# Weight ring of 14 slots, key blocks moved earlier, and the indexer's keys projected in transposed form

## The chip, the cores and the metric

The kernel runs on the 8 cores of one Trainium2 chip. Each of the four pairs of cores computes 64 of the 256 tokens; within a pair, each core writes one half of the 2048 output columns. The cores don't talk to each other. The metric is the device time of the slowest core in microseconds, median over runs.

## What is computed

One decoder layer in float32 with two attention mixers side by side. Cut to what matters here:

```python
h = _rms(x, norm_g)
proj = h @ w_in
(nq, nkc, nvc, nks, nvs, nkw, nvw, ng, nz,
 dq, dk, dv, iq, ik, iw, dz, mg_nsa, mg_dsa) = jnp.split(proj, split_points, axis=-1)
# NSA: compressed, selected and window branches; DSA: the indexer picks keys
score = einsum('bqhs,bqh->bqs', relu(einsum('bqhd,bsd->bqhs', iq, ik)), iw)
_, idx = lax.top_k(score, topk)             # S // 4 keys per query
y = sigmoid(mg_nsa) * (o_nsa @ w_up_nsa) + sigmoid(mg_dsa) * (o_dsa @ w_up_dsa)
x = x + y @ w_out
x = x + (p @ w_ple_proj) * sigmoid(_rms(x, ple_norm_g) @ w_ple_gate)
```

The key and value projections are needed for all 256 tokens on every core, the others for the core's own 64 tokens only.

## The kernel before

All weights are streamed once from memory by SyncE, in chunks of 128 x 2048 floats (1 MB), into a ring of `RING` = 12 slots (96 KB of each partition). From chunk 2 on, two chunks make one transfer of 2 MB. The table `BLOCKS` (L64) sets the order of the blocks and so that of the stream: small, iq, nq, nz, kc, mg0, ks, c1, c2, dq, dk, dz, kw, mg1 to mg3, un0 to ud1, out0, out1, ple, ga, gb. SyncE's loop (L293 to L299) issues a transfer as soon as the slots that it overwrites have been used, which TensorE reports on the semaphore `chunk_used`:

```python
if c + n > RING:
    sp.wait_ge(chunk_used, c + n - RING)
```

Every engine runs an order written by hand, and they meet at semaphores. TensorE has two kinds of blocks:

- `own` (L879): projections of the 64 own tokens, in full float32. A block of 8 chunks has 32 matmuls of 64 weight columns and 512 moving columns (L886), the two halves of the output in the two halves of the array; each matmul leaves two records in the trace. iq, nq, nz, mg0, dq, dz, mg1 to mg3 are such blocks, and so are those behind them.
- `every` (L894): keys and values for all 256 tokens. The four blocks kc, ks, dk, kw have 4 chunks each. ScalarE rounds a chunk to `w_hi` (L426, two buffers), VectorE forms the remainder in place in the ring, `w_lo` (L721), and TensorE makes three products per tile (L905 to L907), 24 matmuls a chunk.

c1 and c2 are the compression's first layers (`compress`, L912, 4 chunks each). Small steps are hooked into the `own` blocks after a chunk: transposes (`turn`, L925), the indexer's rounds (L961), the attention of four heads inside mg1 to mg3.

The block small, the first chunk, holds among others the 64 columns of the indexer's keys, ik. Before, TensorE multiplies h for each half of the tokens with them (L941, 32 matmuls, first all 16 pieces of the contraction for one half of the tokens, then for the other), ScalarE scales the result by the row's norm into `ik2` in four activations (L468), and TensorE transposes it during nq (L976) into `ikT`, which the indexer's rounds read.

## Time and profile before

| | us |
|---|---|
| median of 3 runs | 446.62 (446.52 to 447.32) |
| the profiled execution, device time | 445.9 |
| its span, first to last instruction, slowest core (4) | 444.1 |
| spans of the eight cores | 441.4 to 444.1 |
| TensorE matmul busy | 379.9 |
| VectorE busy | 111.5 |
| ScalarE busy | 87.5 |

The page gives the busy time of each engine, then slices of the span, the queues, the chain that ended last, the costliest groups of instructions, and the transfers with the time from issue to landing. A matmul's end is modelled, so TensorE's busy share is not its load at full speed. The stretches in the rows below give their bounds and length, then for PE, PEld, DVE, ACT and POOL busy us and (x) the number of instructions, then TensorE's granted clock (1.00 is 2.4 GHz), the busy share of the 16 DMA engines and their rate. "DMA to landing" is the time from the issue of a transfer to the last of its 16 completion counts.

### The profile page before, as it was taken

The numbers are of one execution on the slowest core, as the hardware profiler recorded it, in microseconds if no ns is written. First come the engines' busy times: TensorE is split into PE (matmuls) and PEld (weight loads), VectorE is DVE, ScalarE is ACT, GpSimd is POOL, SyncE is SP. The second block draws the span as 40 slices with busy tenths as digits, with TensorE's granted clock in tenths as the row PEclk, the third lists the DMA queues.
The fourth block names the chain that finished last, engine by engine and source line by source line (L and its number), as shares of the span: only waits on it lengthen the run. The fifth ranks groups of instructions, "written<-read, shape, count | busy, mean of one in ns | idle before, by whom it ended". The sixth has DMA issues, their size and how long they took to land.

```text
span 444.1 us, 4620 instructions; the slowest of 8 cores (441.4 to 444.1 us)
## 1 busy us (share of the span) xinstructions
PE 379.9 (86%) x1965; PEld 193.1 (43%) x1965; DVE 111.5 (25%) x231; ACT 87.5 (20%) x151; POOL 20.7 (5%) x49
## 2 busy tenths in 40 slices
PE   0599998659999998689999999999999777776775
PEld 0594332127835873137835863444343212222223
DVE  2924204724204310025214313221310101010101
ACT  2803111014132311124215313123310000000000
POOL 3001001000023001001010001000000000000010
PEclk9999898999898899989899899999998989899999
DMA  7999999999999999999999999999999999999995
GB/s 209 334 342 325 334 342 340 336 336 344 336 334 348 323 331 332 344 342 338 349 341 350 344 341 348 344 345 342 342 338 344 347 339 347 342 344 339 324 333 176
DMA packets 12581, 147.55 MB, mean 332 GB/s; under 512 B 1552, under 2 KB 1936, under 8 KB 3856
## 3 DMA queue, kind: packets, MB, share of 16 engines
q1 hardware_dynamic: 12048, 146.84, 97.4%
q10 hardware_dynamic: 512, 0.42, 0.4%
q8 instruction: 15, 0.25, 0.2%
q14 instruction: 6, 0.05, 0.0%
HBM read 146.99 MB, written 0.26 MB: 332 GB/s over the span
## 4 chain that ended last, share of the span: by engine, by line
PE 51%; DMA 35%; DVE 6%; issue 4%; ACT 3%; POOL 0%; DVEq 0%; ACTq 0%
DMA ring<-in_w_stream 28%; PE acc L886 23%; PE acc L905 7%; PE acc L907 6%; PE acc L906 6%; DMA ring<-in_w_gate 6%; PE acc L941 2%; DMA vec<-in_vec 2%; PE aux_s L1058 2%; PE acc L921 2%; ACT prob L542 1%; DVE x_own L603 1%; DVE w_lo L721 1%; ACT w_hi L426 1%; PE aux_t L956 1%
## 5 line engine op out<-in xcount | busy, mean ns | idle before, releaser
L886 PE MATMUL acc<-ring,h_own 128*64 128x512 f32 x576 | 141.2, 633 | 13.5 <-DMA ring<-in_w_stream 13.5
L886 PEld LDWEIGHTS acc<-ring,h_own 128*64 128x64 f32 x576 | 39.4, 143 | 92.6 <-issue 73.4
L905 PE MATMUL acc<-w_hi,hT_hi 128*128 128x512 f32 x128 | 53.4, 417 | 4.8 <-DVE w_lo L721 4.8
L721 DVE TENSOR_TENSOR w_lo<-ring,w_hi 128x2048 fp32r<-128x2048 f32 x16 | 36.9, 2306 | 73.7 <-ACT w_hi L426 73.7
L907 PE MATMUL acc<-w_lo,hT_hi 128*128 128x512 f32 x128 | 52.7, 412 | 0.0
L906 PE MATMUL acc<-w_hi,hT_lo 128*128 128x512 f32 x128 | 52.7, 412 | 0.0
L426 ACT ACTIVATE w_hi<-ring 128x2048 fp32r<-128x2048 f32 x16 | 30.7, 1916 | 54.4 <-PE acc L907 29.5
L886 PE MATMUL acc<-ring,yT 128*64 128x512 f32 x128 | 30.9, 624 | 12.1 <-DMA ring<-in_w_stream 12.1
L886 PE MATMUL acc<-ring,oT 128*64 128x512 f32 x128 | 32.4, 659 | 5.8 <-DMA ring<-in_w_stream 5.8
L905 PEld LDWEIGHTS acc<-w_hi,hT_hi 128*128 128x128 f32 x128 | 25.9, 202 | 14.4 <-issue 7.7
L907 PEld LDWEIGHTS acc<-w_lo,hT_hi 128*128 128x128 f32 x128 | 25.9, 202 | 5.4
L906 PEld LDWEIGHTS acc<-w_hi,hT_lo 128*128 128x128 f32 x128 | 26.0, 203 | 5.2
L941 PE MATMUL acc<-ring,hT 128*128 128x64 f32 x64 | 14.2, 423 | 16.1 <-DMA ring<-in_w_small 15.9
L886 PEld LDWEIGHTS acc<-ring,yT 128*64 128x64 f32 x128 | 8.8, 143 | 31.4 <-DMA ring<-in_w_stream 16.6
L886 PE MATMUL acc<-ring,x2T 128*64 128x384 f32 (+1 forms) x128 | 16.2, 387 | 7.1 <-DMA ring<-in_w_gate 7.0
L886 PEld LDWEIGHTS acc<-ring,oT 128*64 128x64 f32 x128 | 9.6, 150 | 27.6 <-issue 18.3
L941 PEld LDWEIGHTS acc<-ring,hT 128*128 128x128 f32 x64 | 13.8, 332 | 16.3 <-DMA ring<-in_w_small 15.9
L886 PEld LDWEIGHTS acc<-ring,x2T 128*64 128x64 f32 x128 | 7.5, 136 | 15.4 <-DMA ring<-in_w_gate 7.5
L817 DVE SCALAR_TENSOR_TENSOR mg_t<-mg_t,acc 128x512 f32<-128x512 f32 x4 | 2.8, 688 | 38.2 <-PE acc L886 38.2
L828 DVE TENSOR_SCALAR x<-acc 128x512 f32<-128x512 f32 x2 | 1.4, 692 | 35.4 <-PE acc L886 35.4
L371 POOL TENSOR_TENSOR xf<-kvT,vec 128x240 f32<-128x240 f32 x8 | 7.5, 975 | 54.2 <-ACT kvT L404 54.2
L404 ACT ACTIVATE yT<-aux_t 128x512 f32<-128x512 f32 x2 | 1.2, 597 | 43.8 <-PE aux_t L930 43.8
(192 smaller groups left out, 245.9 us busy)
## 6 DMA issues: line engine op xcount, KB each, us to landing
ring<-in_w_stream SPq DMA_DIRECT2D x63, 2048.0 KB, 23.9
ring<-in_w_gate SPq DMA_DIRECT2D x8, 768.0 KB, 29.2
hT<-in_x_t SPq DMA_DIRECT2D x2, 1024.0 KB, 9.3
ring<-in_w_stream SPq DMA_DIRECT2D x2, 1024.0 KB, 24.2
ring<-in_w_gate SPq DMA_DIRECT2D x3, 512.0 KB, 25.1
ring<-in_w_ple SPq DMA_DIRECT2D x1, 1024.0 KB, 32.4
ring<-in_w_small SPq DMA_DIRECT2D x1, 832.0 KB, 14.2
ring<-in_w_gate SPq DMA_DIRECT2D x2, 256.0 KB, 21.8
```

What stands on the lines that cost most here:

```text
L371: g.tensor_tensor(xf[:, kv, l0:l0 + CSTR, grp * NC:(grp + 1) * NC], view[:, :, half:half + NC], vec[:, at:at + CSTR].unsqueeze(2).to_broad ...
L426: s.activation(w_hi[:, i % HI, :], ring[:, c % RING, :], ACT.Copy).then_inc(w_rounded, 1)
L542: s.activation(prob[:, br, :], prob[:, br, :], ACT.Exp, bias=neg_mx[:, br:br + 1], accum_out=rowsum[:, br + 1 if br < 2 else 3:br + 2 if b ...
L603: v.scalar_tensor_tensor(out=x_own[:, kts, :], in0=src, scalar=one, in1=x_own[:, kts, :], op0=ALU.mult, op1=ALU.add).then_inc(x_picked if ...
L721: v.tensor_tensor(w_lo[:, slot, :], ring[:, slot, :], w_hi[:, i % HI, :].bitcast(F32), ALU.subtract).then_inc(w_split, 1)
L886: e = mm.matmul(o[half * OWN:(half + 1) * OWN, 0:width], src[:, kt, :], w[:, (2 * k + half) * width:(2 * k + half + 1) * width], start=(kt ...
L905: mm.matmul(o[t][:, :], high, w_hi[:, i % HI, cols], start=(kt == 0), stop=False)
L906: mm.matmul(o[t][:, :], low, w_hi[:, i % HI, cols], start=False, stop=False)
L907: e = mm.matmul(o[t][:, :], high, w_lo[:, slot, cols], start=False, stop=(kt == KD - 1))
L921: e = mm.matmul(o[tile * NBP:(tile + 1) * NBP, 0:HID], xf[:, kv, pos, :], w[:, k * HID:(k + 1) * HID], start=(pos < 4), stop=(pos >= CLEN ...
L941: mm.matmul(o[:, t * ID:(t + 1) * ID], hT[:, kt, t * P:(t + 1) * P], w[:, kt * SMALL:kt * SMALL + ID], start=(kt == 0), stop=(kt == KD - 1))
L1058: e = mm.matmul(aux[b][half * OWN:(half + 1) * OWN, out_cols], stationary[:, half * OWN:(half + 1) * OWN], moving[half], start=starts[0], ...
```

## The change

- `RING` goes from 12 to 14. Room in each partition comes from the scratch area of dynamic DMAs, set to 2048 bytes in the call that creates the program, and from two tiles that go: `ik2`, and `hth`, which now lies in `junk`. `w_lo` becomes one tensor for each slot, at the same addresses.
- The blocks are ordered small, iq, nq, kc, nz, ks, c1, mg0, dk, c2, dq, dz, kw; from mg1 on nothing moves. On TensorE, ScalarE, VectorE and GpSimd the steps of each block move with it, and so do the hooks.
- The indexer's keys are projected with the 64 weight columns as the stationary operand and h as the moving one, so that they come out transposed, twice over the partitions. The row's norm, which is then a column's, is brought by a product of ones with two diagonal blocks of it (VectorE, L643 ff. of the new kernel; one matmul in nq), and VectorE multiplies.
- Waits change with the order: `hth` in `junk` waits for the sums of ks and dk, q's norm of dq for the transposes out of `junk`.

SyncE's 13 rows, as the program is built, are the same before and after. The diff (lines that only declare tiles or semaphores left out):

```diff
--- before
+++ after
@@ -61,8 +61,8 @@
-BLOCKS = [("small", 1), ("iq", 8), ("nq", 8), ("nz", 8), ("kc", 4), ("mg0", 8), ("ks", 4), ("c1", 4), ("c2", 4),
-          ("dq", 8), ("dk", 4), ("dz", 8), ("kw", 4), ("mg1", 8), ("mg2", 8), ("mg3", 8),
+BLOCKS = [("small", 1), ("iq", 8), ("nq", 8), ("kc", 4), ("nz", 8), ("ks", 4), ("c1", 4), ("mg0", 8),
+          ("dk", 4), ("c2", 4), ("dq", 8), ("dz", 8), ("kw", 4), ("mg1", 8), ("mg2", 8), ("mg3", 8),
...
@@ -70,7 +70,7 @@
-RING = 12
+RING = 14
...
@@ -100,7 +100,7 @@
-T_SS, T_IQ, T_NQ, T_KC, T_KS, T_DQ, T_DK, T_KW, T_ATT, T_Y, T_X = 1, 2, 3, 4, 5, 6, 7, 8, 9, 17, 19
+T_SS, T_IQ, T_NQ, T_KC, T_KS, T_DK, T_DQ, T_KW, T_ATT, T_Y, T_X = 1, 2, 3, 4, 5, 6, 7, 8, 9, 17, 19
...
@@ -127,7 +127,7 @@
-        w_lo = sb("w_lo", [P, RING, CHUNK], None, F32R)
+        w_lo = [sb(f"w_lo{n}", [P, CHUNK], None, F32R) for n in range(RING)]
...
@@ -219,6 +219,7 @@
+        hth = junk[0:NBP, :].rearrange("p (a n) -> p a n", a=2)
...
@@ -372,13 +372,13 @@
+            k_root(DSA, "dk")
...
-            k_root(DSA, "dk")
...
@@ -463,12 +463,8 @@
-            for t in range(TT):
-                for d in range(2):
-                    s.activation(ik2[:, t, d, :], acc[b][:, t * ID:(t + 1) * ID], ACT.Copy, scale=rstd[:, t:t + 1]).then_inc(small_step, 1)
-            s.activation(small_own[:, :], acc[b][:, TT * ID:TT * ID + SMALL_OWN], ACT.Copy,
-                         scale=rstd[:, TT:TT + 1]).then_inc(acc_out[b], 1)
-            act.wait_ge(acc_out[b], 1)
+            s.activation(small_own[:, :], acc[b][:, T:T + SMALL_OWN], ACT.Copy, scale=rstd[:, TT:TT + 1]).then_inc(small_ready, 1)
+            act.wait_ge(small_ready, 1)
...
@@ -476,7 +472,7 @@
-            turned(BS0, S0_IK, ikT[:, :], aux[BS0][:, 0:T])
+            turned(BS0, S0_IK, key_rstd[:, :], aux[BS0][:, 0:T])
...
@@ -487,47 +483,47 @@
+            high_parts("kc", (0, 1))
...
+            high_parts("kc", (2, 3))
...
-            high_parts("kc", (0, 1))
-            gate_path(0, "nz")
-            high_parts("kc", (2, 3))
             for t in range(TT):
...
+            gate_path(0, "nz")
...
-            high_parts("ks", (0, 1))
+            high_parts("ks", range(KEY_CHUNKS))
+            keys_out(SLC, "ks")
+            block_out("c1", [(hid4[:, 0, :], 0, HID, None)], 0, 1.0)
+            keys_turned(SLC, T_KS)
+            high_parts("dk", (0, 1))
...
-            high_parts("ks", (2, 3))
-            keys_out(SLC, "ks")
-            for kv in range(2):
-                block_out(("c1", "c2")[kv], [(hid4[:, kv, :], 0, HID, None)], 0, 1.0)
-            keys_turned(SLC, T_KS)
+            high_parts("dk", (2, 3))
+            keys_out(DSA, "dk")
+            block_out("c2", [(hid4[:, 1, :], 0, HID, None)], 0, 1.0)
+            keys_turned(DSA, T_DK)
...
+            act.wait_ge(k_ss, 2)
...
-            high_parts("dk", (0, 1))
...
-            high_parts("dk", (2, 3))
...
-            keys_out(DSA, "dk")
-            keys_turned(DSA, T_DK)
...
@@ -647,6 +643,11 @@
+            dve.wait_ge(rstd_ready, 2)
+            dve.wait_ge(drained[BT], T_SS)
+            for t in range(TT):
+                v.tensor_scalar(ssx_junk[:, t * P:(t + 1) * P], ident[:, :], rstd[:, t:t + 1], None, ALU.mult).then_inc(diag_ready, 1)
...
@@ -660,6 +661,11 @@
+            b = bank_of("small")
+            dve.wait_ge(small_ready, 1)
+            dve.wait_ge(drained[BS0], S0_IK)
+            v.tensor_tensor(ikT[:, :], acc[b][:, 0:T], key_rstd[:, :], ALU.mult).then_inc(acc_out[b], 1)
...
@@ -680,7 +686,8 @@
-                    dve.wait_ge(k_ss, 1)
+                    dve.wait_ge(k_ss, 2)
+                    dve.wait_ge(filled[BO], O_HIDT)
...
@@ -696,7 +703,7 @@
-                dve.wait_ge(q_ss, 2 if turn else 1)
+                dve.wait_ge(q_ss, 2 if turn == 2 else 1)
...
@@ -718,10 +725,12 @@
-                    v.tensor_tensor(w_lo[:, slot, :], ring[:, slot, :], w_hi[:, i % HI, :].bitcast(F32),
+                    v.tensor_tensor(w_lo[slot][:, :], ring[:, slot, :], w_hi[:, i % HI, :].bitcast(F32),
...
+            low_parts("kc", (0, 1))
...
+            low_parts("kc", (2, 3))
...
@@ -738,11 +747,11 @@
-            low_parts("kc", (0, 1))
...
-            low_parts("kc", (2, 3))
...
+            low_parts("dk", range(KEY_CHUNKS))
+            k_normed(DSA, "dk")
...
@@ -752,10 +761,7 @@
-            low_parts("dk", (0, 1))
...
-            low_parts("dk", (2, 3))
-            k_normed(DSA, "dk")
...
@@ -904,7 +910,7 @@
-                            e = mm.matmul(o[t][:, :], high, w_lo[:, slot, cols], start=False, stop=(kt == KD - 1))
+                            e = mm.matmul(o[t][:, :], high, w_lo[slot][:, cols], start=False, stop=(kt == KD - 1))
...
@@ -934,18 +940,17 @@
-            for t in range(TT):
-                for kt in range(KD):
-                    if t == 0:
-                        pe.wait_ge(h_ready, kt + 1)
-                    mm.matmul(o[:, t * ID:(t + 1) * ID], hT[:, kt, t * P:(t + 1) * P], w[:, kt * SMALL:kt * SMALL + ID],
+            for kt in range(KD):
+                pe.wait_ge(h_ready, kt + 1)
+                for half in range(2):
+                    mm.matmul(o[half * OWN:(half + 1) * OWN, 0:T], w[:, kt * SMALL:kt * SMALL + ID], hT[:, kt, :],
...
-                    e = mm.matmul(o[half * OWN:(half + 1) * OWN, TT * ID:TT * ID + SMALL_OWN], h_own[:, kt, :],
+                    e = mm.matmul(o[half * OWN:(half + 1) * OWN, T:T + SMALL_OWN], h_own[:, kt, :],
...
@@ -960,7 +965,7 @@
-                pe.wait_ge(drained[BS0], S0_IK)
+                pe.wait_ge(acc_out[bank_of("small")], 1)
                 for e in range(2):
...
@@ -972,8 +977,9 @@
-                    pe.wait_ge(small_step, 2 * TT)
-                    turn(BS0, S0_IK, [ik2[:, t, :, :].rearrange("p a d -> p (a d)") for t in range(TT)])
+                    pe.wait_ge(diag_ready, TT)
+                    bank_free(BS0, S0_IK)
+                    mm.matmul(aux[BS0][:, 0:T], ones[:, :], ssx_junk[:, :], start=True, stop=True).then_inc(filled[BS0], 1)
...
@@ -983,7 +989,7 @@
-            def during_nz(i):
+            def during_kc(i):
...
@@ -993,10 +999,9 @@
-            own("nz", h_own, KD, during_nz)
-            every("kc")
...
-            def during_mg0(i):
+            every("kc", during_kc)
...
+            def during_nz(i):
...
@@ -1004,18 +1009,21 @@
-            own("mg0", h_own, KD, during_mg0)
+            own("nz", h_own, KD, during_nz)
...
-            compress(1, "c2")
...
+            own("mg0", h_own, KD, lambda i: keys_turned("ks", T_KS) if i == 1 else None)
+            every("dk")
+            compress(1, "c2")
...
-                    keys_turned("ks", T_KS)
+                    keys_turned("dk", T_DK)
...
@@ -1040,7 +1048,7 @@
-            def during_dk(i):
+            def during_dz(i):
...
@@ -1048,8 +1056,7 @@
-            every("dk", during_dk)
-            own("dz", h_own, KD, lambda i: keys_turned("dk", T_DK) if i == 4 else None)
+            own("dz", h_own, KD, during_dz)
...
@@ -1244,7 +1251,7 @@
-    nc = bacc.Bacc("TRN2", target_bir_lowering=False, num_devices=CORES)
+    nc = bacc.Bacc("TRN2", target_bir_lowering=False, num_devices=CORES, dynamic_dma_scratch_size=2048)
```

TensorE from the start to the first key block, as built before:

```order
L941 MATMUL acc<-ring,hT 128x64 x32
L948 MATMUL acc<-ring,h_own 64x20 x32
L956 MATMUL aux_t<-sq_sum,ones 128x256 x4
L886 MATMUL acc<-ring,h_own 64x512 x44
L930 MATMUL aux_s<-ident,ik 128x128 x2
L930 MATMUL aux_t<-ident,iq 128x128 x4
L886 MATMUL acc<-ring,h_own 64x512 x8
L969 MATMUL aux_s<-ikT,iqT 64x256 x8
...
L991 MATMUL aux_o<-score,fold 128x256
...
L886 MATMUL acc<-ring,h_own 64x512 x16
L905 MATMUL acc<-w_hi,hT_hi 128x512
```

and after:

```order
L946 MATMUL acc<-hT,ring 64x256 x32
L953 MATMUL acc<-ring,h_own 64x20 x32
L961 MATMUL aux_t<-sq_sum,ones 128x256 x4
L892 MATMUL acc<-ring,h_own 64x512 x44
L982 MATMUL aux_s<-ssx_junk,ones 128x256
L936 MATMUL aux_t<-ident,iq 128x128 x4
L892 MATMUL acc<-ring,h_own 64x512 x8
L974 MATMUL aux_s<-ikT,iqT 64x256 x8
...
L892 MATMUL acc<-ring,h_own 64x512 x4
L911 MATMUL acc<-w_hi,hT_hi 128x512
L912 MATMUL acc<-w_hi,hT_lo 128x512
```

The projection of the indexer's keys (first row) now has 256 moving columns and h as its moving operand, the transpose of `ik` is gone for one matmul of ones, and the first key block follows nq directly; the fold matmul (L991) now stands inside it.

TensorE around the compression blocks, before; the row with 64 is c1 and c2, the transpose of `k_nat` that of ks:

```order
L921 MATMUL acc<-ring,xf 32x256 x64
L886 MATMUL acc<-ring,h_own 64x512 x4
L930 MATMUL aux_t<-ident,k_nat 128x128 x4
L886 MATMUL acc<-ring,h_own 64x512 x4
L1025 MATMUL aux_o<-hid,fold 32x512
L886 MATMUL acc<-ring,h_own 64x512 x8
```

and after, where the first piece is c1 with the start of mg0, and the second c2 with the start of dq:

```order
L927 MATMUL acc<-ring,xf 32x256 x32
L892 MATMUL acc<-ring,h_own 64x512 x8
L936 MATMUL aux_t<-ident,k_nat 128x128 x4
L892 MATMUL acc<-ring,h_own 64x512 x24
...
L927 MATMUL acc<-ring,xf 32x256 x32
L892 MATMUL acc<-ring,h_own 64x512 x4
L936 MATMUL aux_t<-ident,k_nat 128x128 x4
L892 MATMUL acc<-ring,h_own 64x512 x4
L1033 MATMUL aux_o<-hid,fold 32x512
L892 MATMUL acc<-ring,h_own 64x512 x8
```

The transpose of ks' keys moved from behind c1 and c2 into mg0, two chunks behind c1; that of dk's keys (the second one) stands one chunk behind c2.

VectorE from the end of the selection of keys on, before (L721 are the low parts of key blocks, L702 to L706 the norm of keys, L685 to L689 that of q):

```order
L739 TENSOR_TENSOR dist_dsa<-dist_dsa,dist 128x256
L721 TENSOR_TENSOR w_lo<-ring,w_hi 128x2048 x2
L713 SCALAR_TENSOR_TENSOR z_gate<-z_gate,z_raw 128x512
L721 TENSOR_TENSOR w_lo<-ring,w_hi 128x2048 x6
L702 TENSOR_TENSOR junk<-k_nat 128x512
L704 TENSOR_REDUCE ssk<-junk 128x4
L706 TENSOR_TENSOR k_nat<-k_nat,rk 128x512
...
L721 TENSOR_TENSOR w_lo<-ring,w_hi 128x2048 x2
L685 TENSOR_TENSOR junk<-q_nat 128x512
L687 TENSOR_REDUCE ssq<-junk 128x4
L689 TENSOR_TENSOR q_nat<-q_nat,rq 128x512
```

and after, from the norm of nq on:

```order
L694 TENSOR_REDUCE ssq<-junk 128x4
L696 TENSOR_TENSOR q_nat<-q_nat,rq 128x512
L728 TENSOR_TENSOR w_lo<-ring,w_hi 128x2048 x2
L737 TENSOR_TENSOR work<-aux_o,ahead 128x256
...
L748 TENSOR_TENSOR dist_dsa<-dist_dsa,dist 128x256
L720 SCALAR_TENSOR_TENSOR z_gate<-z_gate,z_raw 128x512
L728 TENSOR_TENSOR w_lo<-ring,w_hi 128x2048 x4
L709 TENSOR_TENSOR junk<-k_nat 128x512
L711 TENSOR_REDUCE ssk<-junk 128x4
L713 TENSOR_TENSOR k_nat<-k_nat,rk 128x512
L728 TENSOR_TENSOR w_lo<-ring,w_hi 128x2048 x4
```

The low parts of kc stand ahead of the selection (MAX and MATCH_REPLACE rows) instead of behind it, and those of dk and the norm of dk's keys ahead of the norm of dq.

## Rows read from the trace of the kernel before

**Rows 1.** the page's head, and its table of queues:

```profile
span 444.1 us, 4620 instructions; the slowest of 8 cores (441.4 to 444.1 us)
...
q1 hardware_dynamic: 12048, 146.84, 97.4%
...
HBM read 146.99 MB, written 0.26 MB: 332 GB/s over the span
```

**Rows 2.** spans and granted clock of the cores:

```profile
core 0: 442.6 us, clock 0.903
...
core 4: 444.1 us, clock 0.940
```

**Rows 3.** core 4 by stretches of 40 us; columns as told above:

```profile
20.00:60.00 40.00, 39.73 (x210) 22.96 (x210) 13.17 (x29) 7.74 (x17) 1.49 (x3) 0.95 1.00 334
...
140.00:180.00 40.00, 38.07 (x252) 25.65 (x252) 8.94 (x6) 8.60 (x13) 1.21 (x2) 0.91 0.99 330
...
260.00:300.00 40.00, 39.61 (x237) 17.80 (x237) 9.58 (x41) 9.65 (x32) 1.20 (x2) 0.96 1.00 343
...
340.00:380.00 40.00, 31.23 (x144) 10.06 (x142) 3.45 (x5) 1.19 (x2) 0.00 (x0) 0.93 1.00 344
```

**Rows 4.** core 0 by the same stretches, columns as above:

```profile
140.00:180.00 40.00, 40.00 (x254) 26.34 (x252) 7.35 (x6) 8.08 (x12) 1.21 (x2) 0.86 1.00 342
...
260.00:300.00 40.00, 39.80 (x231) 18.32 (x230) 9.59 (x41) 9.12 (x30) 1.20 (x2) 0.91 0.99 336
```

**Rows 5.** waits of SyncE's queue: total us, times, longest:

```profile
SPq L299 <- PE acc L886: 285.9, 60, 33.4
SPq L299 <- PE acc L907: 84.9, 8, 12.5
```

**Rows 6.** the ring's transfers issued on core 0 in 250:300:

```profile
DMA to landing us min/median/max: 10.7/14.1/15.4
```

**Rows 7.** the same of core 4 in 340:378:

```profile
DMA to landing us min/median/max: 28.8/31.4/32.9
```

**Rows 8.** the same of core 4 in 120:180:

```profile
DMA to landing us min/median/max: 17.3/23.3/33.3
```

**Rows 9.** the same of core 0 in 120:180:

```profile
DMA to landing us min/median/max: 13.5/20.3/29.6
```

**Rows 10.** chain that ended last, its first third: start, length, what:

```profile
21.51 8.79 PE acc L941 x40
...
37.56 22.03 PE acc L886 x88
...
65.02 3.68 PE acc L886 x16
...
105.32 0.50 PE acc L905
```

**Rows 11.** the same chain, its end:

```profile
413.90 24.61 DMA ring<-in_w_gate
438.56 1.99 PE acc L886 x32
```

**Rows 12.** core 4 by blocks: both compressions, kw, then mg1 to mg3:

```profile
163.70:170.50 6.80, 6.80 (x121) 4.00 (x124) 2.07 (x3) 1.95 (x5) 1.21 (x2) 0.92 0.98 345
...
239.60:263.90 24.30, 24.30 (x98) 19.85 (x100) 7.40 (x4) 5.10 (x4) 0.00 (x0) 0.87 0.98 344
263.90:327.70 63.80, 63.05 (x402) 26.79 (x404) 17.00 (x79) 16.74 (x57) 1.20 (x2) 0.96 1.00 342
```

**Rows 13.** TensorE in order of time, late in nq and nz:

```profile
63.91 1.11 PE L969 MATMUL aux_s<-ikT,iqT 64*64 64x256 f32 x16
...
88.87 3.65 PE L886 MATMUL acc<-ring,h_own 128*64 128x512 f32 x16 [2.22 <-DMA ring<-in_w_stream]
```

**Rows 14.** the chain in 262:270: kw's keys and their norm:

```profile
263.96 0.47 ACT k_nat L414
...
268.43 0.69 DVE k_nat L706
```

More of the change, by code:

```diff
@@ L153, in build @@
         k_gain = sb("k_gain", [P, 4])
-        ik2 = sb("ik2", [P, TT, 2, ID])
+        key_rstd = sb("key_rstd", [P, T])
         small_own = sb("small_own", [P, SMALL_OWN])
@@ L233, in build @@
             hz = sb("hz", [NBP, 2, HID], early)
-            hth = sb("hth", [NBP, 2, HID], early)
         kT = sb("kT", [P, 3, GROUPS, T])
@@ L255, in build @@
             sem(n) for n in ("x_step", "x_picked", "sq_ready", "sq_summed", "ssx_step", "rstd_ready", "h_ready", "own_ready"))
-        mask_step, gain_ready, small_step, ng_ready, gates_step = (
-            sem(n) for n in ("mask_step", "gain_ready", "small_step", "ng_ready", "gates_step"))
+        mask_step, gain_ready, small_ready, diag_ready, ng_ready, gates_step = (
+            sem(n) for n in ("mask_step", "gain_ready", "small_ready", "diag_ready", "ng_ready", "gates_step"))
         iq_ready, scored, masked, topk_step, dsa_step = (
```

## The prediction

> **What bounds the kernel now.** I read the page's head and its table of queues first. Between its first and last instruction each core brings 146.99 MB in from memory, and the packets of queue q1, the one SyncE feeds, keep the 16 DMA engines occupied for 97.4% of the span [rows 1]. TensorE is called busy for 86% on the same page, so the second view is the table by stretches, to see whether the transfers are even at full speed when TensorE is behind. They are: on core 4, the slowest [rows 2], the DMA share is 0.99 to 1.00 and the rate 330 to 344 GB/s, in the stretches in which TensorE has no gap as well as in those where it idles a fifth of the time [rows 3]. 147 MB at 342 GB/s are 430 us, which is nearly all of the span.
>
> Third, the waits of the transfers' own queue: SyncE waits 285.9 us for L886 and 84.9 us for L907 to release slots [rows 5]. That looks as if TensorE held the transfers back. It does not, because what SyncE then issues stands behind others: a 2 MB transfer takes 2.097 MB / 342 GB/s = 6.1 us of the stream, but from its issue to its landing pass 31.4 us (median) late in the program [rows 7] and 14.1 us even in the tightest stretch on core 0, 10.7 us at the least [rows 6]. So there are always between 1.7 and 5 transfers in flight, and the engines find work. This time from issue to landing is the **cover**: how much longer a slot could be held before the stream would stop.
>
> Last, the chain that ended last: from 413.90 on it is the last weights' transfer, until 438.51, then 1.99 us of L886 on the last tiles, an activation, two vector operations and the store [rows 11]. The end is set by a stream that never stops, and by a tail of 5.6 us behind it.
>
> **The change part by part.** The sum starts from the profiled execution's own time, 445.9 us (span 444.1 and 1.8 around it), 0.7 below the median of the runs, 446.6.
>
> *Bytes.* The list of transfers is the same (SyncE's 13 rows stand unchanged), and the blocks are only laid out in another order. 146.99 MB stay. 0 us.
>
> *Ring of 14.* A seventh pair is issued at the start ahead of any wait, and later each wait is for a slot released two chunks earlier. That adds one transfer in flight, 6.1 us, to the cover. Is anything there to be won? On core 0 the stretch 260:300, where the cover is at its least, moved 336 GB/s, against 342 in 140:180; on core 4, whose span ends last, the same stretch moved 343 [rows 3, 4]. The upper bound from core 0: 40 us x (1 - 336/342) = 0.7 us. But core 0 ends 1.5 us ahead of core 4 [rows 2], and core 4 has nothing to win there. I take 0 and keep 0.7 for the range.
>
> *The order of blocks.* The key blocks (kc, ks, dk, kw) are what TensorE is slow at: 24.3 us for the four chunks of kw, during which eight land (24.3/3.07) [rows 12]. An own block is eight chunks at 1.84 us (16 records, two chunks, take 3.68 us [rows 10]), 14.7 us, and 16 with the transposes in it, against 24.5 us of transfer; the two compression blocks take 6.8 us for eight chunks [rows 12]. So a key block puts TensorE back by 24.3 - 12.3 = 12 us, an own block lets it regain 8.5 us, a compression block 12.3 - 3.4 = 8.9 us. Before, starting level: dk +12, dz -8, kw +12 is a lag of 16 us as the attention begins. After: kc +12, nz -8, ks +12 (16), c1 -9, mg0 -8 (level), dk +12, c2 -9, dq -8, dz (level), kw +12. The greatest lag is again about 16 us, but now after ks, and only 12 us where the attention starts. With two more slots against the same lag, the least cover rises from 10.7 us to about 17 us. The stages behind (mg1 to mg3 with attention) take 63.8 us for 24 chunks, 74 us of transfer [rows 12], so TensorE is level with the stream well before the end, a few us sooner than before. All of this is hidden by the stream; 0 us. If there were no cover, a us of lag would cost a us.
>
> *Indexer's keys.* Removed: the 32 matmuls of L941, of which 8.79 us stand on the chain after the last piece of h is ready [rows 10], four activations and two transposes. Added: 32 matmuls with 64 columns of weights and 256 moving columns, which are not in the trace. Between 0.14 us each (1.11 us for the eight with 64x256 outputs, L969) and 0.23 us (half of an own matmul, 16 records or eight matmuls in 3.68 us [rows 10, 13]) that is 4.5 to 7.4 us. But now each group waits for its own piece of h, so all but the last pair run while ScalarE still scales h. I take the upper price, since the new ones load fresh weights each time as the own ones do; behind the last piece, about 0.5 us are left. TensorE reaches iq some 8 us sooner than at 37.56, and that is lost again at the latest in the next blocks, where it already waits 2.2 us for each pair of chunks [rows 10, 13]. Added too are one 128x256 matmul, two diagonal scalings and one product on VectorE, all within iq and nq. 0 us.
>
> *New waits.* TensorE now waits for dk's keys at the first chunk of dq, behind c2 alone (3.4 us) and one chunk (1.9 us). The chain it waits for took 263.96 to 269.12, 5.2 us [rows 14]. So at most 1 to 3 us of TensorE stall, with all of dq behind it; against 17 us of cover, 0 us. In kc, VectorE's first two low parts now stand ahead of the q norms, and the second two ahead of the selection of keys, which is wanted only at mg0. ScalarE's tanh into the shared tile waits for a VectorE sum that lies two blocks earlier. 0 us each. The tail is untouched.
>
> Sum: 445.9 + 0 = 445.9 on the profile's footing, 446.6 on that of the runs. I lean 0.2 us down for the 0.7 us of which a slowest core may see a part: **446.4**.
>
> **The rivals.**
>
> *The rate rises with the depth of the queue, or the slow stretches go.* On core 4 the stretches 20:60 and 140:180 moved 334 and 330 GB/s, where later ones moved 343 and 344 [rows 3]. At 344 they would be 1.2 and 1.6 us shorter: 446.6 - 2.8 = 443.8. For it: around the second of them its cover fell to 17.3 us [rows 8]. Against it: core 0 moved 342 in the same stretch with less cover, 13.5 us at the least [rows 4, 9], and with 31.4 us of cover core 4 moves 344, with little more than half of that 343 [rows 3, 6, 7]. So depth is not what made them slow; yet a different order of work beside the stream may. The Trainium skill (DMA: Bandwidth & Descriptors, Specifications) puts a core's share of memory bandwidth at about 358 GB/s; by that alone this stream would take 411 us where 430 are spent, an estimate. No row here reaches that rate over 40 us.
>
> *A new wait starves the ring.* The point from which it decides is the least cover, 17 us after the change: if TensorE stood longer than that in one place, with its release of slots, the stream would stop and could never make it up. The place would be dq's first chunk or the start of kc, where ScalarE and VectorE must split each chunk before TensorE can use it. At a stall of 20 us on top of the lag the price is 3 us: 449.6. Against it: the longest new chain is 5.2 us.
>
> *The slow stretches grow.* The mirror of the first: the heavier key blocks come earlier and closer together; if the loss of 140:180, 1.6 us, came once more on the slowest core, 448.2.
>
> *The change doesn't do what it says*, that is, the cover does not grow because TensorE lags more: the time stays, 446.6.
>
> **How the numbers follow.** About 0.2%, 0.9 us, is what a measurement of this kernel can tell from no change. The forecast with the last rival: 0.67, 445.7 to 447.5. Better rate: 0.21, from 443.8 to 445.7, mostly near the upper end. Starved ring: 0.04. Slow stretches grow: 0.08. Faster 0.21, same 0.67, slower 0.12. The range leaves out a third of the fast case and the dearest slow ones: 444.6 to 448.0.
>
> **What would show it.** The queue's share stays 97 to 98% and the rate 340 to 345 GB/s in every 40 us stretch; the times from issue to landing rise by about 6 us wherever TensorE lags, to 15 us or more at the least; SyncE's total wait is shifted, not removed. TensorE starts on kc at about 76 us instead of 105 [rows 10], and idles more in the later blocks. The chain of the end is again the gates' transfer and 1.99 us of L886's successor. Core 0's stretch 260:300 no longer moves less than its others. I would be wrong if the q1 share fell below 97% in a middle stretch (a starved ring), or if the same bytes at full share moved at another rate throughout.

## The result, and the profile after

The changed kernel takes 450.42 us (median of 9 runs, 447.59 to 451.94), beside 446.80 us for the kernel before in the same session (9 runs, 445.98 to 448.28). The ratio is 1.0065, with a 95% interval of 1.0044 to 1.0086: slower, by 3.6 us in the medians and 2.9 us by the ratio, under 1%. The forecast was 446.4 us and a range of 444.6 to 448.0. The time lies outside it. Here and below, runs in which one die ended over 1% later at a lower granted clock are left out of the ratios: three of the five with a ring of 10, and one each of two other versions.

The profiled execution of the changed kernel took 449.05 us. Its head, its queue of weights and its spans by core, which answer to [rows 1, 2]:

```profile
span 447.3 us, 4621 instructions; the slowest of 8 cores (442.2 to 447.3 us)
...
q1 hardware_dynamic: 12048, 146.84, 96.7%
HBM read 146.99 MB, written 0.26 MB: 329 GB/s over the span
```

```profile
core 0: 442.6 us, clock 0.901
...
core 4: 447.3 us, clock 0.911
...
core 6: 442.5 us, clock 0.961
core 7: 442.2 us, clock 0.961
```

The same bytes came in over a span 3.2 us longer, and the share of the queue fell from 97.4 to 96.7%, so the stream stood still somewhere. The table by stretches says where. First core 4, then core 6, of the changed kernel (columns as in [rows 3]: us, busy us of PE, PEld, DVE, ACT and POOL, then granted clock, DMA share, GB/s):

```profile
100.00:140.00 40.00, 34.42 (x130) 19.03 (x129) 9.63 (x12) 9.65 (x10) 5.39 (x8) 0.76 1.00 341
140.00:160.00 20.00, 20.00 (x125) 13.90 (x125) 4.36 (x4) 3.87 (x6) 1.21 (x2) 0.81 0.83 283
160.00:180.00 20.00, 20.00 (x78) 8.39 (x75) 4.49 (x2) 4.97 (x4) 0.00 (x0) 0.81 1.00 315
180.00:220.00 40.00, 40.00 (x231) 23.57 (x232) 7.90 (x9) 8.35 (x13) 1.92 (x4) 0.98 1.00 342
```

```profile
140.00:160.00 20.00, 20.00 (x141) 8.04 (x140) 4.36 (x4) 4.55 (x7) 1.21 (x2) 1.00 0.99 338
160.00:180.00 20.00, 19.37 (x85) 15.61 (x84) 6.88 (x3) 6.33 (x4) 0.00 (x0) 1.00 1.00 344
```

The kernel before, core 4, in the same two stretches:

```profile
140.00:160.00 20.00, 20.00 (x81) 16.56 (x80) 6.88 (x3) 4.54 (x4) 0.00 (x0) 0.86 0.99 322
160.00:180.00 20.00, 18.07 (x173) 9.09 (x173) 2.07 (x3) 4.06 (x9) 1.21 (x2) 0.95 0.99 338
```

Core 4 lost its time in 140 to 180 us: 283 and 315 GB/s, with a DMA share of 0.83 in the first. Against 342 GB/s, the rate of the stretch behind them, that is 20 x (1 - 283/342) + 20 x (1 - 315/342) = 5.0 us, where the kernel before lost 20 x (1 - 322/342) + 20 x (1 - 338/342) = 1.4 us. The difference, 3.6 us, is about the growth of the span. Later the rate is 342 again. A stream that is never idle elsewhere can't make up what it missed. In the second stretch the engines were busy throughout (1.00) and yet moved only 315 GB/s; why a stream that has just been short moves less is not shown. Core 6 lost almost nothing there, with the same program: its granted clock was 1.00 in these stretches, that of core 4 was 0.81.

The clock isn't all of it. Cores 0 to 5 all had 0.81 in both stretches, all had a DMA share of 0.81 to 0.93 in the first, and ended between 442.6 and 447.3 us. Core 0, which ended first of the six, moved more in the time that was left, beside core 1 of its pair at 289 GB/s; what shares the loss out between the cores stays open. Core 0's stretch:

```profile
140.00:160.00 20.00, 20.00 (x126) 12.13 (x127) 3.73 (x4) 2.54 (x7) 1.21 (x2) 0.81 0.93 345
```

What stood in the way is in the timeline of core 4 between the end of nz and the start of ks (start, length, engine, line, operation, and in brackets the idle time and its releaser):

```profile
120.27 0.70 PE L892 MATMUL acc<-ring,h_own 128*64 128x512 f32 x2
121.02 0.69 ACT L432 ACTIVATE z_raw<-acc,rstd 128x512 f32<-128x512 f32 x1 [10.08 <-PE acc L892]
121.60 0.68 ACT L433 ACTIVATE z_gate<-acc,half_rstd_x 128x512 f32<-128x512 f32 x1
122.17 3.71 ACT L426 ACTIVATE w_hi<-ring 128x2048 fp32r<-128x2048 f32 x2
...
124.12 4.49 DVE L728 TENSOR_TENSOR w_lo<-ring,w_hi 128x2048 fp32r<-128x2048 f32 x2 [1.03 <-ACT w_hi L426]
...
126.55 0.77 PE L911 MATMUL acc<-w_hi,hT_hi 128*128 128x512 f32 x1 [5.58 <-DVE w_lo L728]
```

ScalarE stood idle for 10.08 us, waiting in `gate_path(0, "nz")` for nz's last matmul. The rounding of ks' chunks (L426) is written behind it, though the chunks were in the ring: in a version below, which differs only there, VectorE splits them from 111.80 on. So when nz ends, TensorE needs w_lo of ks at once and must wait until two activations, a rounding and a subtraction have passed: 5.58 us with nothing to do. In the kernel before `gate_path(0, "nz")` stood between two halves of kc's rounding, so that kc's first chunks were split ahead of it, and the longest wait of TensorE for w_lo was 2.4 us. The waits by line, before and after, on core 4 (total us, times, longest):

```profile
PE acc L905 <- DVE w_lo L721: 4.8, 4, 2.4
```

```profile
PE acc L911 <- DVE w_lo L728: 10.1, 3, 5.6
```

Core 6 has the very same wait, but 10 us earlier, at 116.21:

```profile
116.21 0.76 PE L911 MATMUL acc<-w_hi,hT_hi 128*128 128x512 f32 x1 [5.58 <-DVE w_lo L728]
```

The Trainium skill (PSUM — Partial Sum Buffer, Engine vs sequencer instructions) says that the queues of ScalarE and VectorE are strictly first in, first out. The trace agrees: the rounding started at 122.17, 0.57 us behind the start of the second activation, not while ScalarE idled.

How far a transfer was from being late is in the times from issue to landing, of the changed kernel on core 4 and then on core 6, issues in 120 to 180 (they answer to [rows 8, 9]):

```profile
DMA to landing us min/median/max: 9.5/16.6/24.1
```

```profile
DMA to landing us min/median/max: 19.1/27.0/33.9
```

On core 6 the least time is 1.8 us above core 4's 17.3 before [rows 8], not the 6 us that were forecast for the two more slots. On core 4 it fell to 9.5 us. How near to empty that is can be read where a ring was empty: with the changed order and 12 slots (core 1 of a version below) nothing moved in 144 to 147 us, and the transfer issued at 147.3, with no other ahead of it, took 8.8 us:

```profile
144.00:147.00 3.00, 3.00 (x13) 2.52 (x12) 1.29 (x1) 0.00 (x0) 0.00 (x0) 0.81 0.00 0
```

```profile
DMA to landing us min/median/max: 8.8/8.8/8.8
```

So a least time of about 9 us means that a slot came free only when nearly nothing was left to bring in.

The start and the end, in the chain that ended last (first the start, then the end; they answer to [rows 10, 11]):

```profile
15.85 9.98 PE acc L946 x64
...
30.19 2.29 PE acc L892 x8
```

```profile
417.45 24.20 DMA ring<-in_w_gate
...
441.69 1.99 PE acc L892 x32
```

iq starts at 30.19 instead of 37.56, 7.4 us sooner, and the tail is what it was, some 5.6 us behind the last transfer.

### The profile page after: what moved, and what is told of

Same layout as the page of the kernel before. It is cut to its first block, busy times and chain, and to the rows that moved or that the text cites. A ratio compares the mean times of both kernels' runs of the same rounds, so it can differ in the third digit from the quotient of the medians.

```text
span 447.3 us, 4621 instructions; the slowest of 8 cores (442.2 to 447.3 us)
## 1 busy us (share of the span) xinstructions
PE 380.2 (85%) x1965; PEld 188.1 (42%) x1965; DVE 112.0 (25%) x234; ACT 86.3 (19%) x147; POOL 18.6 (4%) x49
## 3 DMA queue, kind: packets, MB, share of 16 engines
q1 hardware_dynamic: 12048, 146.84, 96.7%
## 4 chain that ended last, share of the span: by engine, by line
PE 49%; DMA 38%; issue 4%; DVE 4%; ACT 4%; POOL 0%; SPq 0%; DVEq 0%; ACTq 0%
DMA ring<-in_w_stream 29%; PE acc L892 18%; PE acc L911 8%; PE acc L913 7%; PE acc L912 7%; DMA ring<-in_w_gate 5%; DMA ring<-in_w_small 3%; PE acc L946 2%; PE acc L927 2%; DVE w_lo L728 2%; PE aux_s L1065 2%; ACT prob L538 1%; ACT w_hi L426 1%; PE aux_t L936 1%; PE aux_o L936 1%
## 5 line engine op out<-in xcount | busy, mean ns | idle before, releaser
L892 PE MATMUL acc<-ring,h_own 128*64 128x512 f32 x576 | 143.8, 646 | 4.7 <-DMA ring<-in_w_stream 4.7
L911 PE MATMUL acc<-w_hi,hT_hi 128*128 128x512 f32 x128 | 55.8, 436 | 10.1 <-DVE w_lo L728 10.1
L913 PE MATMUL acc<-w_lo,hT_hi 128*128 128x512 f32 x128 | 55.1, 430 | 0.0
L912 PE MATMUL acc<-w_hi,hT_lo 128*128 128x512 f32 x128 | 54.8, 428 | 0.0
L892 PE MATMUL acc<-ring,oT 128*64 128x512 f32 x128 | 32.2, 646 | 13.6 <-DMA ring<-in_w_stream 13.6
L426 ACT ACTIVATE w_hi<-ring 128x2048 fp32r<-128x2048 f32 x16 | 30.4, 1912 | 53.0 <-PE acc L913 37.3
L911 PEld LDWEIGHTS acc<-w_hi,hT_hi 128*128 128x128 f32 x128 | 27.4, 214 | 19.7 <-issue 14.0
L912 PEld LDWEIGHTS acc<-w_hi,hT_lo 128*128 128x128 f32 x128 | 27.6, 216 | 5.8
L913 PEld LDWEIGHTS acc<-w_lo,hT_hi 128*128 128x128 f32 x128 | 27.3, 214 | 5.9
L946 PE MATMUL acc<-hT,ring 128*64 128x256 f32 x64 | 10.0, 488 | 15.8 <-DMA ring<-in_w_small 15.8
L946 PEld LDWEIGHTS acc<-hT,ring 128*64 128x64 f32 x64 | 5.8, 179 | 19.6 <-DMA ring<-in_w_small 15.8
L709 DVE TENSOR_TENSOR junk<-k_nat 128x512 f32<-128x512 f32 x3 | 2.1, 693 | 26.8 <-ACT v_nat L414 26.8
```

The lines of the kernel that those rows point to most:

```text
L426: s.activation(w_hi[:, i % HI, :], ring[:, c % RING, :], ACT.Copy).then_inc(w_rounded, 1)
L892: e = mm.matmul(o[half * OWN:(half + 1) * OWN, 0:width], src[:, kt, :], w[:, (2 * k + half) * width:(2 * k + half + 1) * width], start=(kt ...
L911: mm.matmul(o[t][:, :], high, w_hi[:, i % HI, cols], start=(kt == 0), stop=False)
L912: mm.matmul(o[t][:, :], low, w_hi[:, i % HI, cols], start=False, stop=False)
L913: e = mm.matmul(o[t][:, :], high, w_lo[slot][:, cols], start=False, stop=(kt == KD - 1))
L946: mm.matmul(o[half * OWN:(half + 1) * OWN, 0:T], w[:, kt * SMALL:kt * SMALL + ID], hT[:, kt, :], start=(kt == 0), stop=(kt == KD - 1))
```

## The experiments

The theory: the 5.6 us that TensorE waits for w_lo at the start of ks come on top of its lag from the key blocks, and on cores with a granted clock of 0.81 the sum empties the ring. Rivals: the order of blocks alone (heavy key blocks closer together), the new projection or the other new waits, and the deeper ring itself. Ratios are each to the kernel before of the same session (medians 445.75, 445.35 and 445.76 us); the three sessions ran on different chips. In the cuts of code and views, `...` stands for lines left out.

**Ring of 14 alone.** The order and the projection of before, with the ring's edits of the change (scratch area, `w_lo` by slot, `hth` in `junk`):

```diff
-RING = 12
+RING = 14
...
-        w_lo = sb("w_lo", [P, RING, CHUNK], None, F32R)
+        w_lo = [sb(f"w_lo{n}", [P, CHUNK], None, F32R) for n in range(RING)]
...
-            hth = sb("hth", [NBP, 2, HID], early)
+        hth = junk[0:NBP, :].rearrange("p (a n) -> p a n", a=2)
...
```

> The kernel before with the ring of 14 alone (scratch area, w_lo by slot and hth in junk with it; the old order of blocks and the old projection of the indexer's keys). Theory A, that the new order lets the ring run dry behind ks: nothing is lost here, 446.0 to 447.0 us, the stretch 140:180 moves at least 338 GB/s on every core, and the least time from issue to landing after the start is about 6 us above the 10.7 of before. Rival B, that a ring of 14 (depth or place of the slots) slows the stream itself: 449 us or more, with a lower rate in all stretches.

Measured: 444.23 us, ratio 0.9960 (0.9945 to 0.9975), faster. Core 6 at a granted clock of 0.81:

```profile
160.00:180.00 20.00, 20.00 (x175) 11.40 (x173) 2.07 (x3) 3.03 (x7) 1.21 (x2) 0.81 0.99 343
```

The time is below the 446.0 us expected at the least: depth brings 1.5 to 1.8 us, so the deeper ring is not the loss. All eight cores had 0.81 in 120 to 180, and their least time from issue to landing there was 15.5 to 17.0 us, some 6 us above that of cores at 0.81 with 12 slots (table below).

**Ring and projection, old order.** As before this one, with the transposed projection of the keys:

```diff
-            for t in range(TT):
-                for kt in range(KD):
-                    if t == 0:
-                        pe.wait_ge(h_ready, kt + 1)
+            for kt in range(KD):
+                pe.wait_ge(h_ready, kt + 1)
+                for half in range(2):
...
```

> All of the change but the order of blocks: ring of 14 and the indexer's keys projected in transposed form, old order. Theory A: 446.0 to 447.0 us, as with the ring alone. Rival C, that the new projection costs (a different granted clock of TensorE from the start on, or a wait in nq): 449 us or more here and not with the ring alone.

Measured: 444.30 us, ratio 0.9968 (0.9954 to 0.9981), the same as without it, and again below what was expected. The projection costs and brings nothing.

**The changed kernel with a ring of 12.**

```diff
-RING = 14
+RING = 12
```

> The changed kernel with a ring of 12, thus new order and new projection. Theory A: the cover is one transfer, 6.1 us, smaller, so the stream stands still some 6 us longer on a core whose ring already ran dry: 454 to 457 us, and a share of the queue well under 1.00 in 140:180. Rival B: as fast as before or faster than the changed kernel, 446 to 450 us.

Measured: 454.61 us, ratio 1.0204 (1.0185 to 1.0222). Core 1, clock 0.81, and core 7, clock 1.00:

```profile
140.00:160.00 20.00, 20.00 (x126) 13.84 (x126) 4.37 (x4) 3.88 (x6) 1.21 (x2) 0.81 0.58 211
```

```profile
140.00:160.00 20.00, 20.00 (x142) 8.26 (x140) 4.17 (x4) 4.55 (x7) 1.21 (x2) 1.00 1.00 332
```

Two slots less, in the same stretch, deepen the hole: 211 GB/s here, 283 on core 4 of the changed kernel. It is a ring that runs empty.

**The wait taken out.** The changed kernel, with ks' first two chunks split ahead of nz's gate:

```diff
+            high_parts("ks", (0, 1))
             gate_path(0, "nz")
...
-            high_parts("ks", range(KEY_CHUNKS))
+            high_parts("ks", (2, 3))
...
+            low_parts("ks", (0, 1))
             z_gated(0, "nz")
-            low_parts("ks", range(KEY_CHUNKS))
+            low_parts("ks", (2, 3))
```

> The changed kernel, with the first two chunks of ks rounded (ScalarE) and split (VectorE) ahead of nz's gate instead of behind it. Theory A1, that the 5.6 us which TensorE waits for w_lo at the start of ks empty the ring: the wait goes, the lag behind ks is 5.6 us smaller, the queue's share in 140:180 is 0.97 or more on every core, 446.5 to 447.5 us. Rival A2, that the low granted clock (0.81 on six cores through kc, nz and ks) makes TensorE too slow by itself: the wait goes but the ring still runs dry, 449 us or more.

Measured: 444.51 us, ratio 0.9963 (0.9948 to 0.9977). Core 0, clock 0.81: VectorE splits ks' first chunks while nz still runs, ks starts right behind nz, and the ring holds.

```profile
111.80 5.34 DVE L729 TENSOR_TENSOR w_lo<-ring,w_hi 128x2048 fp32r<-128x2048 f32 x2 [10.45 <-ACT w_hi L426]
...
117.72 2.28 PE L894 MATMUL acc<-ring,h_own 128*64 128x512 f32 x8
119.93 0.55 PE L913 MATMUL acc<-w_hi,hT_hi 128*128 128x512 f32 x1
```

```profile
140.00:160.00 20.00, 20.00 (x125) 9.70 (x125) 4.04 (x4) 4.55 (x7) 1.21 (x2) 0.81 1.00 342
```

Four changed lines turn the loss of 0.65% into a gain of 0.4%; the time is 2 us below the 446.5 that was expected at the least. This version beats both kernels, but it is only as fast as the ring of 14 in the old order (0.9960): the new order of the blocks brings nothing by itself.

**The kernel before once more**, unchanged, to see its cores at 0.81.

> The kernel before once more, for a second look at its own ring. Theory D, that the ring of 12 was already short on cores with a low granted clock and that this is what the ring of 14 gave back: where TensorE is at 0.81 to 0.87 in 140:180 or 260:300, the rate there is under 340 GB/s on some cores; elsewhere 341 to 346. Rival: the low stretches of the first profile (322 to 336) were chance, and none is seen.

Measured: 445.11 us, one run. Core 6 of it, at 0.81, moved 335 GB/s in 140 to 160, core 0, at 1.00, 342:

```profile
140.00:160.00 20.00, 20.00 (x78) 15.58 (x75) 5.42 (x3) 4.54 (x3) 0.00 (x0) 0.81 0.99 335
```

A small shortage at 0.81 was there before the change already: the least time from issue to landing on core 6 was 10.8 us. That doesn't explain the 322 GB/s of core 4 in the first profile of the kernel before, where the least time was 17.3 us [rows 8] at a clock of 0.86; that slow stretch stays open.

**The kernel before with a ring of 10.**

```diff
-RING = 12
+RING = 10
```

> The kernel before with a ring of 10. Theory D: the least content in flight was 1.6 to 3 MB with 12 slots; 2 MB less empties the ring behind ks and behind kw on most cores, 448 to 452 us, with the queue's share under 0.97 in 140:180 or 240:280. Rival, that depth does not matter between 10 and 14 slots in this order and the gain of the ring of 14 has another source (the scratch area, the shared tile): 445 to 446.5 us.

Measured: 451.90 us, ratio 1.0160 (1.0134 to 1.0187). Core 1 (0.81) and core 2 (0.91) of its profile:

```profile
160.00:180.00 20.00, 20.00 (x172) 12.48 (x171) 2.90 (x4) 2.34 (x6) 1.21 (x2) 0.81 0.67 223
```

```profile
160.00:180.00 20.00, 15.79 (x128) 5.67 (x122) 1.90 (x3) 2.64 (x6) 1.21 (x2) 0.91 1.00 338
```

The old order runs empty too once the ring is short, on the cores with the lower clock alone.

**The wait put into the old order.** The first experiment's kernel, with all of ks rounded behind `merge_gate(0)`, which waits for the end of mg0:

```diff
-            high_parts("ks", (0, 1))
             act.wait_ge(dsa_step, 2)
             merge_gate(0)
-            high_parts("ks", (2, 3))
+            high_parts("ks", range(KEY_CHUNKS))
```

> The ring of 14 in the old order and with the old projection, with the one fault of the new order put in: all of ks is rounded behind mg0's gate, so that TensorE waits at the start of ks. Theory A1, that this wait between two key blocks is the whole loss: TensorE waits 5 to 6 us for w_lo at ks, the ring runs dry behind ks on cores at 0.81, 447 to 451 us. Rival A3, that the wait hurts only together with the new order, which has TensorE start kc without the gaps it had in nz: 444 to 445 us.

Measured: 446.43 us, ratio 1.0029 (1.0013 to 1.0045), 0.7% above the same kernel without the edit, but below the time expected. The waits of TensorE for w_lo on core 1 (total us, times, longest), and its rate:

```profile
PE acc L906 <- DVE w_lo L722: 7.6, 3, 5.1
```

```profile
180.00:220.00 40.00, 39.52 (x194) 20.40 (x185) 11.89 (x11) 11.25 (x13) 2.12 (x5) 0.88 1.00 333
```

The same mistake made elsewhere costs time as well, less than in the changed kernel. The ring hardly ran dry: on the two cores at the lower clock the DMA share stayed at 0.98 or more in each 20 us stretch from 120 to 200, and the least time from issue to landing was 10.0 and 11.3 us. Why it costs less here was not tested.

**No wait, ring of 12.** The version with the wait taken out, and `RING = 12`.

> The changed kernel with ks rounded early (as in the run before this one), and a ring of 12. It asks what the new order costs without its wait. If the new order asks no more of the ring than the old one: 445 to 446.5 us, as the kernel before. If it asks more (kc, nz, ks without a gap): its least content in flight was 2.6 to 3.0 MB with 14 slots, so 0.6 to 1.0 MB with 12, and 447 to 450 us.

Measured: 444.67 us, ratio 0.9986 (0.9971 to 1.0001). It can't be read as meant: in its 10 runs only 2 of 80 cores had the lower clock (below). At the higher clock the new order with 12 slots is as good as anything; what it costs at the lower one was not measured. The table of least times below suggests that it asks 1 to 2 us more of the ring than the old one.

**The ring's edits without the depth.** The first experiment's kernel, and `RING = 12`.

> The kernel before with all that makes room for two more slots (scratch area of 2048 bytes, w_lo by slot, hth in junk with its waits), but still 12 slots. Theory D, that the 0.4% which the ring of 14 gave come from its depth: as the kernel before, ratio 0.999 to 1.001. Rival E, that the room itself did it: ratio 0.996.

Measured: 445.82 us, ratio 1.0004 (0.9990 to 1.0018). Core 6, 0.81, where the ring of 14 moved 343 GB/s:

```profile
160.00:180.00 20.00, 20.00 (x174) 12.38 (x172) 2.55 (x4) 2.33 (x6) 1.21 (x2) 0.81 0.90 299
```

So the 0.4% are the two slots, not the other edits.

**The wait kept, part of the lag taken away.** The changed kernel, with the third product of kc left out (32 of its 96 matmuls, so kc's keys and values lack the part with `w_lo`):

```diff
-                            mm.matmul(o[t][:, :], low, w_hi[:, i % HI, cols], start=False, stop=False)
-                            e = mm.matmul(o[t][:, :], high, w_lo[slot][:, cols], start=False, stop=(kt == KD - 1))
+                            e = mm.matmul(o[t][:, :], low, w_hi[:, i % HI, cols], start=False, stop=(name == "kc" and kt == KD - 1))
+                            if name != "kc":
+                                e = mm.matmul(o[t][:, :], high, w_lo[slot][:, cols], start=False, stop=(kt == KD - 1))
```

> The changed kernel with the third of the three products of kc left out (32 of 96 matmuls; kc's output is then less exact), and everything else as it is, the wait at the start of ks too. Theory A, that the wait costs only because TensorE already lags by kc when it comes: TensorE still waits 5 to 6 us for w_lo at ks, but its lag behind ks is some 8 us smaller, the ring holds, 444 to 445.5 us. Rival F, that the wait lies on the path of the end by itself: 449 us or more.

Measured: 444.05 us, ratio 0.9965 (0.9951 to 0.9978). Core 0, 0.81: the wait is there in full, but ks starts at 117.74 instead of 126.55, and the ring holds.

```profile
117.74 0.76 PE L911 MATMUL acc<-w_hi,hT_hi 128*128 128x512 f32 x1 [5.58 <-DVE w_lo L728]
```

```profile
140.00:160.00 20.00, 20.00 (x127) 9.43 (x127) 4.09 (x4) 4.55 (x7) 1.21 (x2) 0.81 1.00 341
```

The wait costs nothing on a smaller lag, nor does the full lag without the wait (the version with the wait taken out). Together they empty the ring.

**How near the ring came to empty.** The least time from issue to landing of the ring's transfers issued in 120 to 180 us, over the cores of a profile whose granted clock in 140 to 180 was 0.81, in us:

```
kernel                                            cores  least time
old order, ring 12 (before once more)               2    10.8 to 10.9
old order, ring 12, with the ring's other edits     8     8.5 to 10.8
old order, ring 14                                  8    15.5 to 17.0
new order, ring 14, wait taken out                  6    13.6 to 15.8
new order, ring 14, short kc                        6    13.7 to 16.0
new order, ring 14 (the change)                     6     7.9 to 9.5
new order, ring 12                                  6     7.7 to 9.3
```

Two slots give the old order 6 us; the new order takes 1 to 2 us of them back, and the wait the rest.

**All runs by the clock of the core.** Each run lists span and mean granted clock of each core. The clocks fall into two groups, up to 0.93 and from 0.946 on. Left out are the single run of the kernel before once more, and the first profile of the kernel before, in which cores 4 to 7 lay between (0.925 to 0.940). The mean span of the cores in each, in us, with the number of cores:

```
kernel                                   lower clock      higher clock
old order, ring 10                       448.7 (20)       441.9 (20)
old order, ring 12 (before, 2nd session) 442.7 (68)       441.6 (84)
  the same, 1st and 3rd session          442.4 (332)      441.1 (4)
  the same with the ring's other edits   442.4 (90)       441.4 (6)
old order, ring 14                       441.3 (40)       none
  the same with the projection           441.5 (56)       441.4 (16)
old order, ring 14, ks rounded late      443.2 (38)       441.3 (42)
new order, ring 12                       450.9 (40)       442.6 (8)
new order, ring 14 (the change)          445.5 (64)       441.9 (8)
new order, ring 14, wait taken out       441.4 (54)       441.5 (26)
new order, ring 12, wait taken out       443.5 (2)        441.5 (78)
new order, ring 14, short kc             441.4 (40)       441.1 (40)
```

The column of the higher clock hardly moves (441.1 to 442.6). What separates these kernels is in the other: two slots more are worth 1.1 us to a core there in the old order and 5.4 us in the new one, the wait taken out 4.1 us.

## Why the prediction was wrong

**What bounds the kernel: right.** The stream sets the time, the tail is untouched, and a loss of the stream is not made up. Every version whose ring of 14 held ends at 444.0 to 444.5 us, and so does, at the higher clock, the new order with 12 slots and without the wait, at 444.7.

**Bytes, projection, tail: right.** The projection's price was put at 0 us, with iq some 8 us sooner and that lost later: it was 7.4 us, and in the old order the time did not move with it. TensorE started on kc at 74.8 us, forecast was 76; the 105 that it was compared with [rows 10] is a later chunk of kc, as L905 first runs at 99.1 in the kernel before.

**"New waits … 0 us each": this step failed first.** It looked at dk's keys ahead of dq, and at the first w_lo of kc, where TensorE waits 2.09 us on core 4. It did not look at which of ScalarE's steps stands behind nz's gate. The rows of the order showed VectorE's four passes for ks directly behind `z_gate`, and the diff `high_parts("ks", range(KEY_CHUNKS))` behind `gate_path(0, "nz")`. By the durations in the timeline above, two activations of 0.7, a rounding of 1.9 and a subtraction of 2.3 us make the 5.6 us for which TensorE stands. All four passes for ks stood behind the gate, where kc's had been in two halves around it.

**"The greatest lag is again about 16 us": mis-sized.** It priced kc and ks by kw's 24.3 us, at a clock of 0.87 [rows 12], and took no wait. The blocks kc, nz and ks on core 4 after the change:

```profile
74.80:101.90 27.10, 27.09 (x98) 22.36 (x99) 16.82 (x33) 6.31 (x4) 1.43 (x3) 0.77 1.00 340
102.60:121.00 18.40, 18.37 (x73) 5.98 (x72) 0.00 (x0) 2.87 (x5) 5.39 (x8) 0.81 1.00 340
126.50:152.50 26.00, 25.95 (x93) 21.47 (x94) 6.70 (x3) 3.83 (x2) 0.00 (x0) 0.76 0.92 313
```

By the prediction's own working, with 12.3 us for four chunks: 27.1 - 12.3 = 14.8, nz 18.4 - 24.5 = -6.1, the wait 5.6, ks 26.0 - 12.3 = 13.7. The lag is 28 us, not 16. Of the 12 us between them the wait is 5.6, the two key blocks 4.5 and nz the rest.

**"The least cover rises from 10.7 us to about 17 us": the cover was mis-sized too.** The time from issue to landing includes the transfer itself, 8.8 us where nothing stood ahead of it. What could be spent before the stream stops was 10.7 - 8.8 = 1.9 us before and, by the same forecast, 8.0 us after, not 17. Twelve us of added lag against 6.1 us of added depth then leave 1.9 + 6.1 - 12 = -4.0 us: the ring empties. The terms come from different cores and clocks, so that this is near the 5.0 us that core 4 lost in the two stretches is in part luck. On like cores: without the wait the least time was 13.6 to 15.8 us; less the 5.6 us of the wait and 1.7 us for the slow matmuls behind it (last section), 6.3 to 8.5 us are left, under the 8.8 us of a transfer with nothing ahead.

**"I take 0" for the ring of 14: mis-sized.** "Depth is not what made them slow" holds on the profile's core 0, at a clock of 0.86 in 140 to 180 [rows 4], but not for cores at 0.81: 299 GB/s at a DMA share of 0.90 with 12 slots, 343 with 14. Measured, the term is -1.5 to -1.8 us, where the upper bound was 0.7.

**The rival "A new wait starves the ring" was the right mechanism**, with a chance of 0.04 and a price of 449.6 us beside 450.42. Its place was wrong (dq's first chunk or the start of kc), and so was its threshold: 5.6 us were enough where 20 were asked for, so that its price came near is luck. The sign by which the forecast would be wrong appeared: a DMA share of 0.83 in 140 to 160 on core 4, and 96.7% over the whole span.

**The other rivals.** The rate did not rise with depth, except where the ring had been short; the slow stretch of 140 to 180 did grow, but because the ring emptied.

**The sum with measured terms:** -1.5 to -1.8 us for the ring, 0 for the projection, and then the emptied ring. The version with the wait taken out and the changed kernel differ in that alone: 1.0065 - 0.9963, or 4.6 us. Together that is 2.8 to 3.1 us, beside 2.9 by the ratio and 3.6 in the medians. The last term is a difference of two measured times and not worked out from the lag, so this adds up the loss but doesn't explain its size.

## What to carry to other kernels

Where a stream sets the time and a ring feeds it, add up the lag of the engine that frees the slots on the core with the lowest granted clock, and compare it with the time from issue to landing less what a transfer takes with nothing ahead of it. A wait that is harmless in one place can cost most of its length on top of the greatest lag, here 4.6 us for one of 5.6 us. When blocks are reordered, go through each in-order engine and ask which step waits for the end of a block, and whether the next block's preparation is written behind it: splitting the first chunks ahead of the step that waits cost nothing here and was worth 1%. Compare kernels core by core at like clocks, since a median of slowest cores hides which cores the change hurts. And try the parts of a change alone: here two more slots in the old order gave all that could be had.

## What the runs showed of the hardware

- **The granted clock differs between pairs of cores that run the same program at the same time.** Cores 0 and 1, 2 and 3, 4 and 5, 6 and 7 were in the same group in each of the 588 pairs of the 147 timed runs; which pairs had the lower clock changed from run to run. The Trainium skill (TensorE: Matmul & The Clock Gate, Seeing it yourself) tells of a peak-current limit that sets a whole die to 13/16 of 2.4 GHz. The value agrees with the 0.81 here. The extent doesn't: cores 4 and 5 had 0.81 in 140 to 180 beside cores 6 and 7 at 1.00. What picks the pairs stays open.
- **What the clock costs a matmul.** Core 6 at 1.00 and core 4 behind its wait, matmuls of the key block:

```profile
122.09 0.39 PE L911 MATMUL acc<-w_hi,hT_hi 128*128 128x512 f32 x1
122.32 0.39 PE L912 MATMUL acc<-w_hi,hT_lo 128*128 128x512 f32 x1
```

```profile
129.25 0.63 PE L911 MATMUL acc<-w_hi,hT_hi 128*128 128x512 f32 x1
129.67 0.63 PE L912 MATMUL acc<-w_hi,hT_lo 128*128 128x512 f32 x1
...
132.24 0.43 PE L911 MATMUL acc<-w_hi,hT_hi 128*128 128x512 f32 x1
132.51 0.43 PE L912 MATMUL acc<-w_hi,hT_lo 128*128 128x512 f32 x1
```

From start to start these are 0.23 us at 1.00, 0.26 at 0.81, and 0.43 for the first ten behind the wait of 5.58 us, where the granted clock was 0.50 (126 to 130 us), the level of 1.2 GHz. So that wait also cost some 10 x (0.43 - 0.26) = 1.7 us afterwards.
- **Depth doesn't raise the rate.** In the 40 us stretches from 60 to 380 us the eight cores moved 337 to 346 GB/s with 12 slots (the kernel before once more) and 339 to 347 with 14 (the ring alone). Depth decides whether the stream stops. It isn't all that decides the rate: core 4 of the first profile moved 330 in 140 to 180 [rows 3] with 17.3 us at the least [rows 8], and core 4 of the changed kernel 315 at a DMA share of 1.00.
